# First projection unit by halves of 256 tokens, with its weights loaded between the input's blocks

## What was changed

Unit 0 is multiplied for the first two blocks of tokens over all `k`, then for the last two. Turned blocks, `h_hi` and `h_lo` are made in sixteen steps `s` (eight `k` for each half of the tokens) instead of eight. The transfers are put in the order block 0, block 1, weights of unit 0 (two halves), block 2, block 3. The squares of blocks 1 and 3 go from ScalarE to VectorE. Of units 1 and 2, GpSimd and VectorE take one half of the low part each; before, GpSimd had all of unit 1 and VectorE all of unit 2. The copy of unit 1 to its high part stands behind the last step of `h_hi`. The row factors are spread (`spread_r`) behind the whole unit.

```diff
--- before.py
+++ after.py
@@ -210,7 +210,8 @@
     return 16 * sum(len(UNITS[v][2]) for v in range(u + 1) if raw_slot(v) == raw_slot(u))
 
 
-POOL_FIRST = 2
+HALVES = 2
+POOL_FIRST = 3
 
 
 def split_count(u):
@@ -219,11 +220,11 @@
 
 
 def lo_dve_count(u):
-    return max(1, split_count(u) - 1)
+    return split_count(u)
 
 
 def lo_pool_count(u):
-    return 2 * (u + 1) - 1
+    return u + 1
 
 
 
...
...
@@ -522,8 +523,7 @@
             return (w_lo[:, s, :] if s < SPLIT else w_lo_over_keys if s == SPLIT else w_lo_over_input)[:, 0:size_of(u)]
 
         def wait_lo(eng, u):
-            if u >= POOL_FIRST or u == 0:
-                eng.wait_ge(lo_dve, lo_dve_count(u))
+            eng.wait_ge(lo_dve, lo_dve_count(u))
             if u < POOL_FIRST:
                 eng.wait_ge(lo_pool, lo_pool_count(u))
 
@@ -574,13 +574,17 @@
             if TURNS.index(task):
                 eng.wait_ge(*turn_kept(TURNS[TURNS.index(task) - 1]))
             else:
-                eng.wait_ge(h_lo_ready, KT)
+                eng.wait_ge(h_lo_ready, HALVES * KT)
 
         def wait_turn_kept(eng, task):
             eng.wait_ge(*turn_kept(task))
 
-        def x_bank(k):
-            return banks[2 + k % X_BANKS]
+        def x_place(s):
+
+            return banks[2 + s % X_BANKS][:, 0:PAIR]
+
+        def blocks_of(half):
+            return slice(2 * half, 2 * half + 2)
 
         def as_blocks(rows, like):
 
@@ -629,15 +633,18 @@
                     at += cols
 
 
-            for t in range(TT - 1):
+            def load_rows(t):
                 sp.dma_start(x_rows[:, t, :], a["window"][t * P:(t + 1) * P, :]).then_inc(x_in[t], 16)
+
+            load_rows(0)
+            load_rows(1)
             for half, done in ((0, first_in), (1, raw_full[raw_slot(0)])):
-                if half:
-                    sp.dma_start(x_rows[:, TT - 1, :], a["window"][(TT - 1) * P:, :]).then_inc(x_in[TT - 1], 16)
                 ((matrix, _, _, c0, cols),) = UNITS[0][2]
                 k0, nk = half * KT // 2, KT // 2
                 sp.dma_start(raw_of(0).rearrange("p (k c) -> p k c", c=cols)[:, k0:k0 + nk, :],
                              a[matrix][0][k0 * P:(k0 + nk) * P, c0:c0 + cols].rearrange("(k p) c -> p k c", p=P)).then_inc(done, 16)
+            load_rows(2)
+            load_rows(3)
             load_unit(1)
             load_unit(2)
             sp.dma_start(square[:, P:], a["c_square"][:, P:]).then_inc(orders_in, 16)
@@ -801,35 +808,42 @@
                 else:
                     wait_taken(pe, u)
 
+            def first_projection():
+
+                w_hi_0, w_lo_0 = (w.rearrange("p (k c) -> p k c", c=PAIR) for w in (hi_of(0), lo_of(0)))
+                pe.wait_ge(lo_dve, 1)
+                for half in range(HALVES):
+                    tokens = slice(half * PAIR, (half + 1) * PAIR)
+                    for k in range(KT):
+                        pe.wait_ge(h_lo_ready, half * KT + k + 1)
+                        if half == 0 and k == KT // 2:
+                            wait_lo(pe, 0)
+                        for b in range(2):
+                            cols = slice(b * P, (b + 1) * P)
+                            mm = three_passes(banks[b][:, tokens], w_hi_0[:, k, cols], w_lo_0[:, k, cols], h_hi[:, k, blocks_of(half), :],
+                                              h_lo[:, k, blocks_of(half), :], k == 0, k == KT - 1)
+                            if half == 1 and k == KT - 1:
+                                mm.then_inc(unit_done if b else block_done, 1)
+                        for s in {0: {0: (6,), 1: (7,), 6: (8, 9, 10)}, 1: {n: (11 + n,) for n in range(5)}}[half].get(k, ()):
+                            turn_x(s)
+                spread_r()
+
             def projection(u):
 
                 kind, _, _ = UNITS[u]
-                if u == 0:
-                    pe.wait_ge(lo_dve, 1)
-                else:
-                    wait_lo(pe, u)
+                wait_lo(pe, u)
                 if u >= 2:
                     wait_banks_read(u - 2)
                 hi, lo = hi_of(u).rearrange("p (k c) -> p k c", c=PAIR), lo_of(u).rearrange("p (k c) -> p k c", c=PAIR)
                 first = banks_of(u)
                 blocks = [(b, k) for b in range({"z": 2, "k": 2, "kq": 1}.get(kind, 0)) for k in range(KT)]
-                if u == 0:
-                    blocks.sort(key=lambda block: block[1])
                 for place, (b, k) in enumerate(blocks):
-                    if u == 0:
-                        pe.wait_ge(h_lo_ready, k + 1)
-                        if k * PAIR == UNIT // 2:
-                            wait_lo(pe, 0)
                     mm = three_passes(banks[first + b][:, :], hi[:, k, b * P:(b + 1) * P], lo[:, k, b * P:(b + 1) * P],
                                       h_hi[:, k, :, :], h_lo[:, k, :, :], k == 0, k == KT - 1)
                     if kind != "kq" and place == 2 * KT - 1:
                         mm.then_inc(unit_done, 1)
                     elif b == 0 and k == KT - 1:
                         mm.then_inc(block_done, 1)
-                    if u == 0 and b == 1 and k in (1, 2):
-                        turn_x(X_BANKS + k - 1)
-                    if u == 0 and b == 1 and k == 6:
-                        spread_r()
                     if u == 2 and place == 0:
                         turn_small()
                     beside(u, place)
@@ -945,11 +959,18 @@
                                        start=k == 0, stop=k == FT - 1)
                 mm.then_inc(unit_done, 1)
 
-            def turn_x(k):
-
-                pe.wait_ge(h_lo_ready, k - X_BANKS + 1)
-                for t in range(TT):
-                    mm = pe.transpose(x_bank(k)[:, t * P:(t + 1) * P], x_rows[:, t, k * P:(k + 1) * P], ident)
+            def turn_block(s, t):
+
+                k = s % KT
+                return pe.transpose(x_place(s)[:, t % 2 * P:(t % 2 + 1) * P], x_rows[:, t, k * P:(k + 1) * P], ident)
+
+            def turn_x(s):
+
+                pe.wait_ge(h_lo_ready, s - X_BANKS + 1)
+                half = s // KT
+                for t in (2 * half, 2 * half + 1):
+                    pe.wait_ge(x_in[t], 16)
+                    mm = turn_block(s, t)
                 mm.then_inc(x_turned, 1)
 
             def turn_small():
@@ -984,17 +1005,16 @@
                 pe.matmul(banks[5][0:TOK, 0:1], ident[:, OWN_AT:P], r_rows[:, TT - 1:TT], start=True, stop=True).then_inc(r_spread, 1)
 
             pe.wait_ge(ident_in, 16)
-            for t in range(TT):
-                if t == TT - 2:
-                    pe.wait_ge(vec_in, 16 * 3)
-                    pe.transpose(banks[0][:, 0:3 * KT], vec_rows[:, :], ident[0:3 * KT, 0:3 * KT]).then_inc(small_turned, 1)
-                pe.wait_ge(x_in[t], 16)
-                for k in range(X_BANKS):
-                    mm = pe.transpose(banks[2 + k][:, t * P:(t + 1) * P], x_rows[:, t, k * P:(k + 1) * P], ident)
-                    if t == TT - 1:
-                        mm.then_inc(x_turned, 1)
-
-            for u in range(FRONT - 2):
+            pe.wait_ge(x_in[0], 16)
+            for s in range(X_BANKS):
+                turn_block(s, 0)
+            pe.wait_ge(vec_in, 16 * 3)
+            pe.transpose(banks[0][:, 0:3 * KT], vec_rows[:, :], ident[0:3 * KT, 0:3 * KT]).then_inc(small_turned, 1)
+            pe.wait_ge(x_in[1], 16)
+            for s in range(X_BANKS):
+                turn_block(s, 1).then_inc(x_turned, 1)
+            first_projection()
+            for u in range(1, FRONT - 2):
                 projection(u)
                 if u == 2:
 
@@ -1086,10 +1106,11 @@
                 cols = slice(half * UNIT // 2, (half + 1) * UNIT // 2)
                 act.activation(hi_of(0)[:, cols], raw_of(0)[:, cols], ACT.Copy).then_inc(whi_ready, 1)
 
-            def start_h(k):
-
-                act.wait_ge(x_turned, k + 1)
-                act.activation(h_hi[:, k, :, :], x_bank(k)[:, :].rearrange("p (t q) -> p t q", t=TT), ACT.Copy,
+            def start_h(s):
+
+                half, k = s // KT, s % KT
+                act.wait_ge(x_turned, s + 1)
+                act.activation(h_hi[:, k, blocks_of(half), :], x_place(s).rearrange("p (t q) -> p t q", t=2), ACT.Copy,
                                scale=gain_cols[:, k:k + 1]).then_inc(h_hi_ready, 1)
 
             def split_hi(u):
@@ -1271,24 +1292,23 @@
 
                 act.wait_ge(x_in[t], 16)
                 if t:
-                    act.wait_ge(rows_squared, t)
-                act.activation(squares[:, :], x_rows[:, t, :], ACT.Square, accum_out=stat[:, 0, t:t + 1]).then_inc(rows_squared, 1)
-
-            for t in range(TT - 1):
-                square_rows(t)
-            split_first(0)
+                    act.wait_ge(squared_act, 1)
+                act.activation(squares[:, 0, :], x_rows[:, t, :], ACT.Square, accum_out=stat[:, 0, t:t + 1]).then_inc(squared_act, 1)
+
+            square_rows(0)
             act.wait_ge(small_turned, 1)
```

(71 more changed lines are left out.)

## The computation

```python
def rms_norm(x, g):
    y = x * rsqrt(mean(x * x, axis=-1) + EPS)
    return y * g

h = rms_norm(x, norm_mix)
proj = h @ w_in            # (512, 1024) @ (1024, 3840)
qa, ka, va, qb, fb, ib, gb, qc, kc, vc = split(proj, split_at, axis=-1)
...                        # the mixers on these
x = x + mix @ w_out        # then the MLP and the side input
```

## Baseline

| | |
|---|---|
| time, median of 3 runs | 294.43 us (293.76 to 294.52) |
| the profiled execution's own time | 295.15 us |
| span of the slowest core, in the trace | 293.4 us (eight cores: 288.4 to 293.4) |
| TensorE matmuls, busy | 272.5 us, 93% of the span, 1743 instructions |
| VectorE, ScalarE, GpSimd, busy | 58%, 53%, 24% of the span |
| granted TensorE clock, mean of the cores | 0.991 to 0.994 |
| chain that ended last: TensorE, DMA, VectorE, ScalarE | 75%, 10%, 7%, 3% |
| copy of a whole unit of weights to its high part, ScalarE L1106 | 1.91 us mean |
| first matmul of unit 1 | 32.01 us from the start of the span |

### Its profile

The page is one execution under the profiler, slowest core; times in us unless marked ns, Lnnn a source line. Parts: engine busy times, 40 slices in busy tenths (PEclk is TensorE's granted clock), DMA queues, the critical chain, the costliest instruction groups (busy, mean ns, idle before and its releaser), DMA issues.

```text
span 293.4 us, 4482 instructions; the slowest of 8 cores (288.4 to 293.4 us)
## 1 busy us (share of the span) xinstructions
PE 272.5 (93%) x1743; PEld 205.0 (70%) x1743; DVE 169.1 (58%) x297; ACT 154.8 (53%) x259; POOL 70.7 (24%) x60
## 2 busy tenths in 40 slices
PE   0699999999999999999999999999999999999880
PEld 0568887998899997669878999764646465733350
DVE  0188371936766223476685628989997975410243
ACT  2594535253474014447665854978989783420110
POOL 0036000699996000900000000210430503100000
PEclk9999999999999999999999999999999999999996
DMA  6998855545444047797434899989999999999921
GB/s 160 304 308 230 268 137 155 153 138 169 120 143 145 2 131 143 200 344 139 147 123 117 274 315 325 312 306 309 310 310 303 300 345 328 359 325 313 341 71 36
DMA packets 44995, 65.70 MB, mean 224 GB/s; under 512 B 2001, under 2 KB 29273, under 8 KB 44973
## 3 DMA queue, kind: packets, MB, share of 16 engines
q1 hardware_dynamic: 43615, 63.39, 69.4%
q10 hardware_dynamic: 1358, 2.01, 3.6%
HBM read 65.11 MB, written 0.29 MB: 223 GB/s over the span
## 4 chain that ended last, share of the span: by engine, by line
PE 75%; DMA 10%; DVE 7%; ACT 3%; issue 2%; SPq 1%; POOL 0%; ACTq 0%; DVEq 0%
PE bank L792 51%; PE bank L944 6%; PE bank L892 5%; DMA raw_late<-in_window 4%; DMA bias<-bias_table 3%; DMA b_keys<-in_c_pad 3%; DVE w_lo L554 2%; PE bank L1056 2%; PE bank L688 2%; PE bank L746 1%; PE bank L728 1%; ACT w_hi L1106 1%; PE bank L923 1%; PE bank L734 1%; PE bank L701 1%
## 5 line engine op out<-in xcount | busy, mean ns | idle before, releaser
L792 PE MATMUL bank<-w_hi,h_parts 128*128 128x256 f32 (+2 forms) x368 | 66.1, 282 | 0.0
L792 PE MATMUL bank<-h_parts,w_hi 128*128 128x512 f32 x160 | 53.2, 415 | 0.7 <-DVE h_parts L1591 0.7
L792 PEld LDWEIGHTS bank<-w_hi,h_parts 128*128 128x128 f32 (+1 forms) x368 | 52.1, 174 | 2.1 <-issue 1.6
L554 DVE TENSOR_TENSOR w_lo<-raw_ring,w_hi 128x2048 fp32r<-128x2048 f32 (+1 forms) x14 | 31.4, 2245 | 34.2 <-ACT w_hi L1106 21.2
L792 PE MATMUL bank<-w_lo,h_parts 128*128 128x256 f32 (+2 forms) x184 | 50.1, 275 | 0.0
L792 PEld LDWEIGHTS bank<-h_parts,w_hi 128*128 128x128 f32 x160 | 29.7, 195 | 7.8 <-issue 2.5
L792 PE MATMUL bank<-h_parts,w_lo 128*128 128x512 f32 x80 | 32.3, 403 | 0.0
L792 PEld LDWEIGHTS bank<-w_lo,h_parts 128*128 128x128 f32 (+1 forms) x184 | 31.8, 173 | 0.0
L1791 POOL TENSOR_TENSOR act_t<-conv_y 128x128 f32<-128x128 f32 x11 | 14.7, 1338 | 51.7 <-DVE conv_y L1464 51.7
L1106 ACT ACTIVATE w_hi<-raw_ring 128x2048 fp32r<-128x2048 f32 x14 | 26.7, 1910 | 0.0
L1464 DVE SCALAR_TENSOR_TENSOR conv_y<-bank,conv_cols,conv_y 128x64 f32<-128x64 f32 x88 | 20.6, 279 | 8.8 <-ACT conv_y L1172 8.0
(11 more groups left out here) (244 smaller groups left out, 524.3 us busy)
## 6 DMA issues: line engine op xcount, KB each, us to landing
raw_ring<-in_w_in SPq DMA_DIRECT2D x10, 1024.0 KB, 7.4
raw_late<-in_w_up SPq DMA_DIRECT2D x6, 1024.0 KB, 9.4
raw_ring<-in_w_up SPq DMA_DIRECT2D x6, 1024.0 KB, 11.0
raw_more<-in_w_up SPq DMA_DIRECT2D x4, 1024.0 KB, 6.7
raw_ring<-in_w_in SPq DMA_DIRECT2D x6, 512.0 KB, 6.7
raw_ring<-in_w_out SPq DMA_DIRECT2D x3, 1024.0 KB, 9.2
raw_more<-in_w_down SPq DMA_DIRECT2D x3, 1024.0 KB, 11.3
raw_ring<-in_w_down SPq DMA_DIRECT2D x3, 1024.0 KB, 14.9
```

The source lines that it names most:

```text
L554: ins = eng.tensor_tensor(lo_of(u)[:, cols], raw_of(u)[:, cols], hi_of(u)[:, cols].bitcast(F32), ALU.subtract)
L792: mm = pe.matmul(dst, *((x, w) if weights_move else (w, x)), start=first and n == 0, stop=last and n == 2)
```

## Measured

Slower: a run takes 4.7% more time than it did.

| | before | after |
|---|---|---|
| time, median of 4 runs of each | 294.1 us (292.96 to 294.52) | 307.17 us (305.94 to 310.23) |
| ratio, 95% interval | | 1.0466 (1.0384 to 1.0549) |
| the profiled execution's own time | 295.15 us | 305.94 us |
| span of the slowest core | 293.4 us | 304.1 us |
| TensorE matmuls, busy | 272.5 us | 274.3 us |

The kernel became 13.1 us slower. TensorE is busy only 1.8 us longer. The loss is complete by unit 4, whose matmuls start 12.1 us later and then run as before; the last row of the table is the mark by which the experiments are read. Single executions of these kernels, the one before included, come out far longer at a lower granted clock on one half of the cores (318.07 us for one of the kernel before), and the ratios leave them out.

What follows compares the result with a forecast made beforehand. The prediction took TensorE to bound this stretch; unit 1 starting 2.6 us later, less 0.2 absorbed, gave 294.4 + 2.4 = 296.8 us. It expected 294.2 to 299.4 us, 8 times in 10.

Steps and rivals of the forecast that it cites:

- The side: Whole kernel: slower, given a chance of 0.72; faster 0.14, the same 0.14.
- the two that the prediction named: TensorE waits for GpSimd's low parts: unit 0's second weights to 21.6 us (+1.8 idle), unit 1's low half to 34.6.
- 1.8 were forecast: Unit 0 on TensorE: 96 matmuls of 256 tokens, +0.5 us, and twelve transposes now between matmuls, +1.3.
- That unit 0 would start 2.1 us earlier: Unit 0's first matmul at about 14.1 us instead of 16.2, as its first weights land at 10.9 instead of 12.6.
- That TensorE alone would be near zero, -2.1 + 0.5 + 1.3: Unit 0: earlier start -2.1 us, shorter matmuls +0.5, transposes between matmuls +1.3, before any waits.
- That the second weights come late, a pause of 1.8 us to 21.6: Unit 0: copy behind the eighth h copy, GpSimd low part to 21.6 us, TensorE done at 19.8, +1.8 idle.
- The clock's price: A gap as TensorE speeds up may keep it slow longer, up to 2.5 us more.
- That unit 1 starts at 34.6 us, when GpSimd has its low half: Unit 1's copy stands behind the sixteenth h copy, about 30.2 us; start at 34.6 instead of 32.0, +2.6 us.
- That all later work would only shift: After unit 1's start, a chain through TensorE and self-released transfers carries all 2.6 us to the end, less 0.2 absorbed.

## Looking back

### Why the prediction was wrong

It said slower, 296.8 us, at most 299.4; the kernel takes 307.2. The side was right, the size a fifth of the real one. The side was no luck: with the row root taken out of the way, what is left are two waits for GpSimd's low parts, 5.7 us together, which are the two that the prediction named, and that kernel still took 1.0341 (1.0299 to 1.0384) of the time before.

**The main cause.** In the changed kernel VectorE makes the row root (eleven small operations) behind the last step of h (the input, turned and times its gain), and ScalarE copies unit 1 behind its own last step, so that GpSimd starts its low parts just when the root is under way. Two of the root's operations take 2.24 and 2.26 us instead of 0.16, the root ends at 39.3 us, and TensorE, done with unit 0, stands still for 5.2 us. The same order also holds back unit 0's second weights (2.5 us of pause) and unit 2 (1.5 us), and after each long pause TensorE's clock is at half for some 3 us. With the halves kept and these places put right, the kernel took 297.4 us, 1.003 (0.9994 to 1.0065) of the time before; with unit 0 whole and only the places of the root, of unit 1's copy and of the low parts changed it took 302.0 us, 1.018 (1.0106 to 1.0254). (The kernel before took 296.45 us in these runs.) So the order of the queues, with the exclusion between VectorE and GpSimd and the clock behind it, makes the loss, all but the 0.9 us (at most 1.9) that the first of these ratios leaves; in a whole unit it makes 5.3 of the 13.1 us. That run did not move unit 0's second weights, so their pause and the clock behind it (2.5 and 1.8 us) are in the rest. For the remainder, which appears only together with the halves, the cause is argued and not measured by itself; the traces fit it, as the halves have the last step of h done near the end of unit 0 (33.1 us on the slowest core) instead of well ahead of it (25.7 us before).

**The account** on the slowest cores, to the start of unit 2, which went from 34.85 to 46.54 us (+11.7): first matmul earlier, -2.5; pause for the second weights, +2.5; half clock behind it, 18 matmuls in 3.89 us where full clock needs 2.1, +1.8; pause for the root, +5.2; the row factors spread at half clock, 2.05 for 0.98 us, +1.1; unit 1, 3.6 for 2.8 us, +0.8; pause ahead of unit 2, +1.5. That makes 10.4, and the 1.3 us left are the more and shorter matmuls and transposes of unit 0, for which 1.8 were forecast.

**That unit 0 would start 2.1 us earlier:** right, 2.5 on the slowest cores and 2.6 in the median.

**That TensorE alone would be near zero, -2.1 + 0.5 + 1.3:** right. The kernel with halves and without the waits has it: it starts its first matmul about 2 us earlier and unit 1 at the same time as before (30.2 for 30.3 us).

**That the second weights come late, a pause of 1.8 us to 21.6:** right in kind, it was 2.5 us, to 21.98. VectorE's squares were under way until 19.6 us, and GpSimd's low part, begun at 19.0, took 2.82 instead of 2.39 us. The clock's price was named as possible, up to 2.5 us, but left out of the sum; it was paid on six of the eight cores, and on the slowest one it was 1.8. With only ScalarE's copy of these weights put ahead of the seventh h copy the kernel took 304.5 us, 2.7 less.

**That unit 1 starts at 34.6 us, when GpSimd has its low half:** this is the step that failed. It started at 41.45. GpSimd's low half itself came later than forecast, at 36.8 us, as unit 0 ran late and the copy of unit 1 began at 32.5 us instead of 30.2. But the greater part is a wait that the sum does not have: the prediction followed the copy and GpSimd and left out VectorE, where the change had moved the root and then unit 1's other half behind sixteen low parts of h. TensorE spreads the row factors ahead of unit 1, so it waits for the root. The trace of before had the warning: one of the root's operations took 2.27 us there too (22.14 us), beside a low part on GpSimd from 22.00 us. It cost nothing then, as the root was not awaited until 29.6 us.

```profile
22.00 4.77 POOL L554 TENSOR_TENSOR w_lo<-raw_ring,w_hi 128x1024 fp32r<-128x1024 f32 x2 [2.18 <-ACT w_hi L1106]
...
22.14 2.27 DVE L1387 SCALAR_TENSOR_TENSOR r_rows<-stat,r_rows 128x4 f32<-128x4 f32 x1
```

**Exclusion of the two engines:** the Trainium skill has it in "SBUF — State Buffer", section "Who interferes with whom": "A DVE instruction with two SBUF inputs contends with a GpSimd instruction that reads SBUF", and of the pair of ports that the two share it says that whoever issues first has it for the whole instruction. The traces agree: 2.24 and 2.26 us beside GpSimd's low parts, at most 0.17 us throughout when GpSimd had none to make.

**That all later work would only shift:** right in kind. The stretch of unit 4 starts 11.8 us later on the slowest core, and the last products of the down projection end 10.8 us later (285.8 for 275.0 us).

One thing stays open: with only the low parts taken from GpSimd, or only the root moved, the kernel won 1.0 and 2.5 us of the 13.1 in the medians, and with everything moved ahead at once and the exclusion left in, 1.2 us; the first of these lies within the scatter of the runs. The pieces do not add up singly, and the runs give no separate price for each.

### What to carry to other kernels

When a stage is cut into more steps, look at what stands behind it in the queue of every engine, and not only at the engine that computes: each item behind the last step is now as late as that step. Two engines that exclude each other can be ordered by a wait, as here GpSimd behind the root, and dividing one task between them can take longer than one of them alone (3.4 us for 2.3 here). A single repair is a poor test where each one uncovers the next wait. A tiny operation of ten times its usual length in a trace of before is a warning, even while nobody waits for it.

### What the runs showed of the hardware that was not expected

- Small operations of VectorE on 128 x 4 numbers waited as long as GpSimd's 128 x 1024 low part ran, 2.2 to 2.4 us each, and with the root moved to 20 us one operation slipped in between two of GpSimd's (24.00 us, 0.16 us long, between 2.34 and 2.25). VectorE's low parts of h, which read one operand from PSUM, ran beside GpSimd unhindered: with the order put right, three in 1.27 us from 21.77 us, while GpSimd was at work from 21.52 to 23.92.
- A `tensor_scalar` with a single input in SBUF was kept out as well (1.88 and 2.34 us for 0.17). The Trainium skill, "SBUF — State Buffer", section "Who interferes with whom", counts `tensor_scalar` among the operations that can take the shared ports. The trace agrees.
- The clock after a pause is not a matter of the pause alone. In the changed kernel a pause of 2.5 us ahead of 22 us was followed by a granted clock of 0.50 from 23 to 25 us on core 3, while core 2 kept 1.00 after a pause of 3.1 us. The Trainium skill, "TensorE: Matmul & The Clock Gate", Part 1, states that the array falls to 1.2 GHz after idleness and returns to 2.4 GHz under sustained work; the 0.50 behind the 5.2 us pause agrees.
- At the start of the kernel before, the first twelve matmuls of 512 tokens stepped at 0.43 us (5.46 us for all twelve with the start) and later ones at 0.23, with a granted clock of 1.00 in the rows of both stretches. The same matmuls at a granted clock of 0.50, in the whole unit with the changed places (40.2 to 41.5 us), stepped at 0.43 as well. So the matmuls' own pace shows the lower level there, the clock's row does not.
